# Memory rows turned in the mix's output stage, key products first, query norm folded into the score scale

## The edit

The memory's norm, turn and split move from the cross attention into the mix's output stage, where the four transposes stand between the two weight blocks, and both of its blocks use banks 0 to 3. The cross attention takes the key product first, then turns x, then query and value. The query rows are no longer multiplied by their inverse norm; the inverse norm times the score factor is the scale with which the scores leave PSUM. The query and key transposes both stand after the value product. The first four tiles of the output weights are rounded ahead of attention. The buffer z is given back before the mix's output stage.

```diff
-def mix_out(k, y):
+def mix_out(k, y, mh, ml):
...
             def _(e):
                 e.dma_start(g[:, :], k.at("g_out")).then_inc(g_loaded, 16)
+                e.dma_start(gm[:, :], k.at("g_mem")).then_inc(mem_loaded, 16)
+                e.dma_start(mem[:, :, :], k.i["mem"][0].rearrange("(t p) d -> p t d", p=P)).then_inc(mem_loaded, 16)
                 stream.load(e)
...
                 stream.round_block(e, 0, pe_jobs, stream.SPLIT)
-                stream.round_block(e, 1, pe_jobs)
+                norm_scalar(e, mems, mjunk[:, :], mss, mms, mem_squared, mem_to_root, mem_rooted, loads=[(0, mem_loaded, 32)])
+                stream.round_block(e, 1, pe_jobs, 0, stream.SPLIT)
+                for n in range(4):
+                    high_part(e, MEM_AT + n, k, quarter(mh, n // 2, n % 2), pe_jobs, mem_highs)
+                stream.round_block(e, 1, pe_jobs, stream.SPLIT)
...
-                for b in range(2):
-                    stream.multiply(e, b, hh, hl, False, owners, freed, pe_jobs)
+                stream.multiply(e, 0, hh, hl, False, owners, freed, pe_jobs)
+                for n in range(4):
+                    t, half = n // 2, n % 2
+                    bank_free(e, MEM_AT + n, owners, freed)
+                    e.wait_ge(mem_rows, t + 1)
+                    transpose_job(e, k.bank[(MEM_AT + n) % 8], [memn[:, t, (half * 4 + q) * P:(half * 4 + q + 1) * P] for q in range(4)],
+                                  k.ident[:, :], pe_jobs)
+                stream.multiply(e, 1, hh, hl, False, owners, freed, pe_jobs)
...
-def cross_attention(k):
+def cross_attention(k, mh, ml):
...
-        units = [Unit([(qT[:, 2 * h + a, t * P:(t + 1) * P], kT[:, h, a, :]) for a in range(2)], MT, XD ** -0.5, None, None,
+        units = [Unit([(qT[:, 2 * h + a, t * P:(t + 1) * P], kT[:, h, a, :]) for a in range(2)], MT, qr[:, NH * t + h:NH * t + h + 1], None, None,
...
-                        [(k.at(("xa_wq", "xa_wk", "xa_wv", "xa_wo")[b // 2]).rearrange("(k p) n -> p k n", p=P), b % 2 * 512, 512,
-                          firsts[b], MT if 2 <= b < 6 else TT) for b in range(8)])
+                        [(k.at(("xa_wk", "xa_wq", "xa_wv", "xa_wo")[b // 2]).rearrange("(k p) n -> p k n", p=P), b % 2 * 512, 512,
+                          firsts[b], counts[b]) for b in range(8)])
...
             def _(e):
-                norm_scalar(e, src, v_tok[:, 0, :], ss, ms, squares_ready, to_root, rooted, loads=[(TT, mem_loaded, 64)])
                 stream.round_first(e, pe_jobs)
-                for n in range(n_norm):
-                    high_part(e, n, k, turned[n], pe_jobs, highs)
-                stream.round_block(e, 0, pe_jobs, stream.SPLIT)
+                for t in range(TT + 1):
+                    if t < TT:
+                        if t:
+                            e.wait_ge(squares_ready, t)
+                        e.activation(v_tok[:, 0, :], src[t], ACT.Square, accum_out=ss[:, t:t + 1]).then_inc(squares_ready, 1)
+                        stream.round_block(e, 0, pe_jobs, stream.SPLIT + t, stream.SPLIT + t + 1)
+                    if t:
+                        e.wait_ge(to_root, t)
+                        e.activation(ms[:, t - 1:t], ms[:, t - 1:t], ACT.Sqrt).then_inc(rooted, 1)
...
+                    if b == 1:
+                        for n in range(8):
+                            high_part(e, X_FIRST + n, k, quarter(hh, n // 2, n % 2), pe_jobs, highs)
+                        stream.round_block(e, 2, pe_jobs, stream.SPLIT)
...
             @block.vector
...
-                head_norm(q_tok, TT, 0, 1)
...
+                e.wait_ge(q_rooted, 2)
+                e.reciprocal(qr[:, 0:NH * TT], st[:, 0:NH * TT]).then_inc(done, tl.one())
+                e.wait_ge(done, tl.n)
+                e.tensor_scalar(qr[:, 0:NH * TT], qr[:, 0:NH * TT], XD ** -0.5, None, ALU.mult).then_inc(done, tl.one())
...
             @block.tensor
             def _(e):
+                for b in range(2):
+                    stream.multiply(e, b, mh, ml, False, owners, freed, pe_jobs)
+                for n in range(8):
                     t, half = n // 2, n % 2
...
-                e.wait_ge(vector_freed, n_norm)
-                for b in range(6):
-                    h, l = (hh, hl) if b < 2 else (mh, ml)
+                e.wait_ge(vector_freed, 8)
+                for b in range(2, 6):
+                    h, l = (hh, hl) if b < 4 else (mh, ml)
                     stream.multiply(e, b, h, l, False, owners, freed, pe_jobs)
-                    if b == 3:
-                        e.wait_ge(heads_ready, TT)
-                        for n in range(8):
-                            bank_free(e, q_heads + n, owners, freed)
-                            transpose_job(e, k.bank[(q_heads + n) % 8], [q_tok[:, t, n * P:(n + 1) * P] for t in range(TT)],
-                                          k.ident[:, :], pe_jobs)
-                e.wait_ge(heads_ready, TT + MT)
+                for n in range(8):
+                    bank_free(e, Q_HEADS + n, owners, freed)
+                    transpose_job(e, k.bank[(Q_HEADS + n) % 8], [q_tok[:, t, n * P:(n + 1) * P] for t in range(TT)],
+                                  k.ident[:, :], pe_jobs)
+                e.wait_ge(heads_ready, MT)
```

More of the change, by code:

```diff
@@ L995, in mixers @@
         k.section_ends()
-def mix_out(k, y):
+def mix_out(k, y, mh, ml):
     nc = k.nc
     g_loaded, squares_ready, to_root, rooted, rows_ready, pe_jobs, vector_freed, vec, highs = k.sems[:9]
-    owners = ["V"] * 16
+    mem_loaded, mem_squared, mem_to_root, mem_rooted, mem_rows, mem_highs = k.sems[16:22]
+    MEM_AT = 12
+    owners = ["V"] * 20
     freed = {"V": vector_freed}
@@ L1012, in mix_out @@
         w_out = k.at("w_out").rearrange("(k p) n -> p k n", p=P)
-        stream = Stream(k, "o_w", c, k.sems[9:16], [(w_out, b * 512, 512, 8 + 4 * b, 4) for b in range(2)])
+        stream = Stream(k, "o_w", c, k.sems[9:16], [(w_out, b * 512, 512, 8 + 8 * b, 4) for b in range(2)])
+        gm, mem, memn = k.sb("o_gm", [P, DM], ctx=c), k.sb("o_mem", [P, MT, DM], ctx=c), k.sb("o_memn", [P, MT, DM], ctx=c)
+        mjunk = k.sb("o_mjunk", [P, DM], ctx=c)
+        mss, mms, mrs = (k.sb(n, [P, 8], ctx=c) for n in ("o_mss", "o_mms", "o_mrs"))
+        mems = [mem[:, t, :] for t in range(MT)]
         yv = y[:, :, :, :].rearrange("p t m d -> p (t m) d")
@@ L1063, in _ @@
                     low_part(e, n, k, quarter(hh, n // 2, n % 2), quarter(hl, n // 2, n % 2), highs, n + 1, vector_freed)
-                for n in range(8, 16):
-                    b, t = (n - 8) // TT, (n - 8) % TT
+                norm_vector(e, vec, tl, mems, [gm[:, :]] * MT, memn, mss, mms, mrs, mem_squared, mem_to_root, mem_rooted, mem_rows,
+                            loads=[(0, mem_loaded, 32)])
+                for n in range(8, 20):
+                    if n // 4 == MEM_AT // 4:
+                        q = n - MEM_AT
+                        low_part(e, n, k, quarter(mh, q // 2, q % 2), quarter(ml, q // 2, q % 2), mem_highs, q + 1, vector_freed)
+                        continue
+                    b, t = (n - 8) // 8, (n - 8) % 8
                     e.wait_ge(pe_jobs, n + 1)
@@ L1077, in _ @@
                 e.wait_ge(vector_freed, 8)
-                for b in range(2):
-                    stream.multiply(e, b, hh, hl, False, owners, freed, pe_jobs)
+                stream.multiply(e, 0, hh, hl, False, owners, freed, pe_jobs)
[6 more added lines that the diff above has]
+                stream.multiply(e, 1, hh, hl, False, owners, freed, pe_jobs)
         k.section_ends()
-def cross_attention(k):
+def cross_attention(k, mh, ml):
     nc = k.nc
-    g_loaded, mem_loaded, squares_ready, to_root, rooted, rows_ready, pe_jobs, vector_freed, scalar_freed, vec, \
+    g_loaded, gains_loaded, squares_ready, to_root, rooted, rows_ready, pe_jobs, vector_freed, scalar_freed, vec, \
         s_ready, p_ready, sink_ready, q_root, q_rooted, heads_ready, highs = k.sems[:17]
-    tiles = MT + TT
-    n_norm = 2 * tiles
-    owners = ["V"] * n_norm + ["A"] * (2 * TT + 2 * MT) + ["V"] * 8 + ["A"] * (2 * MT) + ["V"] * NH
+    K_FIRST, X_FIRST, Q_FIRST, V_FIRST, Q_HEADS, K_HEADS = 0, 4, 12, 20, 24, 32
+    base = K_HEADS + NH
+    owners = ["A"] * 4 + ["V"] * 8 + ["A"] * 12 + ["V"] * 12
     freed = {"V": vector_freed, "A": scalar_freed}
[L1094 to L1098, removed]
     with ExitStack() as c:
@@ L1101, in sb @@
             return k.sb("x_" + name, shape, dt, ctx=c)
-        g, gm, gq, gk = sb("g", [P, DM]), sb("gm", [P, DM]), sb("gq", [P, 2]), sb("gk", [P, 2])
-        mem = sb("mem", [P, MT, DM])
-        xn = sb("xn", [P, tiles, DM])
+        g, gq, gk = sb("g", [P, DM]), sb("gq", [P, 2]), sb("gk", [P, 2])
+        xn = sb("xn", [P, TT + 1, DM])
         hh, hl = sb("hh", [P, KT, SEQ], F32R), sb("hl", [P, KT, SEQ], F32R)
         ss, ms, rs = sb("ss", [P, 8]), sb("ms", [P, 8]), sb("rs", [P, 8])
```

(99 more changed lines are left out.)

## What the kernel has to compute

```python
for l in range(DEPTH):                      # DEPTH = 2, x is 512 x 1024
    ...                                     # four mixers give y, 512 x 1024
    y = rms_norm(y.reshape(B, L, N_MIXERS, GROUP_W), g_out[l]...).reshape(B, L, D)
    x = x + y @ w_out[l]
    x = x + memory_cross_attention(rms_norm(x, g_xa[l]), rms_norm(mem, g_mem[l]), ...)
    x = x + peer_ffn(rms_norm(x, g_ffn[l]), ...)

def memory_cross_attention(h, m, wq, wk, wv, wo, g_q, g_k):   # m is 256 x 1024, 4 heads of 256
    q = rms_norm((h @ wq).reshape(B, L, XA_HEADS, XA_DIM), g_q)
    k = rms_norm((m @ wk).reshape(B, M, XA_HEADS, XA_DIM), g_k)
    v = (m @ wv).reshape(B, M, XA_HEADS, XA_DIM)
    s = jnp.einsum('blhd,bmhd->bhlm', q, k) * (XA_DIM ** -0.5)
    p = jax.nn.softmax(s, axis=-1)
    return jnp.einsum('bhlm,bmhd->blhd', p, v).reshape(B, L, D) @ wo
```

## Baseline

| | |
|---|---|
| median of the timed runs | 4473.63 us |
| the profiled execution, and its span | 4473.44 us, 4471.7 us |
| mean granted TensorE clock | 0.966 |
| TensorE matmul busy | 4146.2 us (93%) |
| VectorE, ScalarE, GpSimd busy | 2617.4, 1514.7, 2073.7 us |
| rounding waits for used-up slots of the cross attention's ring, both layers | 172.4 us in 82 waits |
| longest wait of TensorE for a low weight part there | 3.0 us |

### Its profile

The page is one execution under the profiler, slowest core; times in us unless marked ns, Lnnn a source line. Parts: engine busy times, 40 slices in busy tenths (PEclk is TensorE's granted clock), DMA queues, the critical chain, the costliest instruction groups (busy, mean ns, idle before and its releaser), DMA issues. The chain is left out here.

```text
span 4471.7 us, 57627 instructions
## 1 busy us (share of the span) xinstructions
PE 4146.2 (93%) x18760; PEld 3373.6 (75%) x18760; DVE 2617.4 (59%) x5086; ACT 1514.7 (34%) x2741; POOL 2073.7 (46%) x1274
## 2 busy tenths in 40 slices
PE   7777889999999999999977778899999999999999
PEld 5355777878888788888863567778788887888887
DVE  6773422877686455555576635228776864555554
ACT  3243333434333322222232433334343343222222
POOL 7502533646555544444374035336465565444443
PEclk9998999999999999999988889999999999999999
DMA  3102224465574866666431022244665748666664
GB/s 110 38 1 90 95 69 137 144 203 175 167 214 142 257 195 190 194 193 192 132 97 33 12 83 90 75 140 149 197 189 154 216 144 256 193 195 190 195 190 139
DMA packets 504914, 656.66 MB, mean 147 GB/s; under 512 B 293856, under 2 KB 299104, under 8 KB 501600
## 3 DMA queue, kind: packets, MB, share of 16 engines
q1 hardware_dynamic: 203616, 519.45, 36.3%
q10 hardware_dynamic: 301056, 134.24, 10.9%
HBM read 508.88 MB, written 144.70 MB: 146 GB/s over the span
## 5 line engine op out<-in xcount | busy, mean ns | idle before, releaser
L1758 DVE TENSOR_TENSOR t_hots<-t_stages,t_hots 128x512 fp32r<-128x512 f32 x256 | 618.8, 2417 | 604.5 <-ACT t_hots L1572 604.5
L1611 POOL TENSOR_TENSOR t_ul<-t_u,t_uh 128x1024 fp32r<-128x1024 f32 x252 | 609.1, 2418 | 579.5 <-ACT t_uh L1513 579.5
L1783 PE MATMUL bank<-h_high,t_uh 128*128 128x512 f32 x2048 | 805.7, 393 | 27.8 <-POOL t_ul L1611 13.6
L1783 PE MATMUL bank<-h_low,t_uh 128*128 128x512 f32 x2048 | 803.1, 392 | 0.0
L1783 PE MATMUL bank<-h_high,t_ul 128*128 128x512 f32 x2048 | 799.8, 391 | 0.0
L1825 PE MATMUL bank<-t_v_early,t_hots 128*128 128x512 f32 x3072 | 710.9, 391 | 12.5 <-DVE t_hots L1758 12.5
L1825 PE MATMUL bank<-h_high,t_hots 128*128 128x512 f32 x3072 | 706.7, 389 | 0.0
L1825 PEld LDWEIGHTS bank<-t_v_early,t_hots 128*128 128x128 f32 x3072 | 579.3, 189 | 134.1 <-DVE t_hots L1758 13.4
L1825 PEld LDWEIGHTS bank<-h_high,t_hots 128*128 128x128 f32 x3072 | 576.6, 188 | 119.7
L1628 POOL TENSOR_TENSOR t_v_early<-t_stages,t_v_early 128x1024 fp32r<-128x1024 f32 x128 | 306.2, 2392 | 393.3 <-ACT t_v_early L1568 393.3
L1628 POOL TENSOR_TENSOR h_high<-t_stages,h_high 128x1024 fp32r<-128x1024 f32 x128 | 307.7, 2404 | 379.9 <-ACT h_high L1568 379.9
(11 more groups left out here) (388 smaller groups left out, 6172.7 us busy)
## 6 DMA issues: line engine op xcount, KB each, us to landing
t_u<-in_peer_u SPq DMA_DIRECT2D x256, 512.0 KB, 3.6
t_stages<-in_peer_v SPq DMA_DIRECT2D x256, 512.0 KB, 4.1
acts<-t_act ACTq DMA_DIRECT2D x256, 256.0 KB, 3.1
gates<-t_stages ACTq DMA_DIRECT2D x128, 512.0 KB, 5.7
t_stages<-acts SPq DMA_DIRECT2D x256, 256.0 KB, 4.3
t_stages<-gates SPq DMA_DIRECT2D x256, 256.0 KB, 4.5
p_w_raw<-in_peer_wq SPq DMA_DIRECT2D x64, 256.0 KB, 3.1
m_w_raw<-in_w_in SPq DMA_DIRECT2D x48, 256.0 KB, 2.7
```

Source lines behind the costliest of these rows:

```text
L1611: e.tensor_tensor(ul[:, n % 2, :, :], u[:, n % 2, :, :], uh[:, n % 2, :, :].bitcast(F32), ALU.subtract).then_inc(u_split, 1)
L1758: e.tensor_tensor(al[:, s, :], a_in[:, s, :], ah[:, s, :].bitcast(F32), ALU.subtract).then_inc(act_split, 1)
L1783: mm = e.matmul(k.bank[n % 2][:, :], a[:, n % 2, q, :], b[:, q, :], start=(q == 0 and m == 0), stop=(q == KT - 1 and m == 2))
```

## Timing with the edit

The kernel needs nearly the same time, 0.26% less.

The changed kernel takes 4462.76 us, median of nine runs (4461.43 to 4472.10), against 4475.66 us before (nine runs). The ratio is 0.9974 with a 95% interval of 0.9962 to 0.9986: 6 to 17 us faster. The forecast was 4446 us, 28 us faster. The profiled execution took 4467.8 us, 5 us over the median, with a span of 4466.0 us.

The account below looks back on a forecast made before the run. TensorE was taken to set the time while weights feed it, its standing between products being the cost. 15 - 6.5 - 1 + 13 - 5.5 + 3 - 4 = 14 us a layer, 28 for two, gave 4446 us, range 4433 to 4461.

Parts of the forecast that it names:

- The strongest way to slower: Key product tied to GpSimd's weight tiles stays at half clock: some 17 us more a layer, 4480 us; slower 0.02.
- The first product earlier: Between mix and first cross product: with memory rows ready, the key product needs weights alone, starting near 415; gains 15 us a layer.
- The turn of x behind the key product: After the key product: turning the rows of x, by the eight low parts and their lead, costs about 6.5 us a layer.
- The cold clock: In the cross attention's products: an allowance of 1 us a layer lost to a cold clock.
- The query norm's stall: Between products: the 6.7 us wait and the 6.5 us of transposes after it go, gaining 13 us a layer.
- The transposes behind the value product: Before attention: query and key transposes leave about 8.5 us standing in place of 3, costing 5.5 us a layer.
- The output weights rounded ahead: Before the output product: TensorE's longest wait for a low part goes, gaining 3 us a layer.
- The mix's cost: In the mix: four transposes, a short wait for banks and 1.5 MB ahead of its weights cost about 4 us a layer.

## Afterwards

### Why the prediction was right in its direction and wrong in its size

The forecast was 4446 us, with a range of 4433 to 4461, and a chance of 0.93 that the kernel gets faster. It got faster, by 13 us in place of 28, and ended at 4462.76 us, just outside the range. The strongest way to slower that was named, a key product at half clock through all 96 matmuls, did not come: only its first twelve steps were slow, and it took 26.2 us.

The main cause of the measured gain is that the query norm left the chain between products. With that one part alone, in the old order, the kernel took 4456.3 us against 4478.66, which is more than the whole change gains; with the query rows multiplied again inside the changed kernel it took 4478.31 us, and the gain was gone. What took half of the possible gain away is the new order, key product first: the same two ideas in the old order took 4448.2 us, where the whole change took 4463.79 us on the same chip. The prediction did count the order's costs (x turned behind the key product, a cold clock, transposes behind the value product), at 13 us a layer; priced in the same way they were 16.2 us, of which the query transposes' 3.4 us stay in any order. It never weighed them against what the order buys.

Not all of these 15.6 us are shown to be the order's. In both layers the output product ran 1.6 us longer in the changed kernel, by matmuls at half clock that the kernel before also had. And in each of the changed kernel's two profiles VectorE met GpSimd once in an expert section, told in the last section, which the kernel with the order kept did not.

Point by point, first layer, forecast and measured:

- The first product earlier, forecast 15 us: the gap fell from 24.35 to 10.45 us, 13.9 us. Right. What the sum did not ask is what the old order would have given: with only the memory's work gone from the head, and x turned first, the gap is 16.8 us. Key first buys 6.4 us of the 13.9, and it is paid for with the turn of x, the second cold start and the transposes behind the value product below.
- The turn of x behind the key product, forecast 6.5 us: 8.0 us (446.33 to 454.33). ScalarE takes up the first high part only at 448.77, 2.4 us after the first transpose, after the last rounding of weights and two copies of the key rows. Mis-sized by 1.5 us.
- The cold clock, forecast 1 us: the key product took 26.2 us in place of 24.2, and its granted clock was 0.90, where it was 1.00 when it followed the query product. Its first twelve steps are 0.43 us each, which is the 1.2 GHz level (0.51 granted in the first 5.3 us), and those behind them 0.23 us, the 2.4 GHz level (1.00 granted). The query product did not become warm for that: it follows 4.3 us of idle time and starts with twelve steps of 0.43 us, where there were seven, and took 46.0 us against 45.1. So among the three products one cold start became two, and the two terms together are 2.9 us in place of 1. Mis-sized by 1.9 us.
- The query norm's stall, forecast 13 us: 14.2 us went (499.66 to 513.85, the wait, the transposes partly at half clock, with 0.61 granted over the stretch, and a wait of 1.0 us for a bank). But the value product grew from 22.3 to 24.0 us. Net 12.5, right within 1 us.
- The transposes behind the value product, forecast minus 5.5: 8.5 us in place of 3.2, minus 5.3. Right, and a cost of the order: with the query transposes between key and value product, where they take 3.4 us at full clock, it stays 3.2 us, so 1.9 of the 5.3 us are the order's.
- The output weights rounded ahead, forecast 3 us: 0.5 us. This is the step that failed by most of its size. The 3.0 us wait for a low weight part was read from the view of waits as if nothing else held TensorE there. Before, the low parts of the attention output (x_hl, 4.87 us on VectorE from 575.35) ended at 580.2 and the first low weight part at 580.6; with the weights ready ahead, those low parts are the wait. With the lead taken out of the changed kernel the gap is 3.0 us, with it 2.5 (2.54 <-DVE x_hl in its row).
- The mix's cost, forecast 4 us: 1.9 us (62.0 to 63.9 us from its first transposes to its last matmul), which is the four transposes and nothing more. The 1.5 MB ahead of its weights and the wait for banks cost nothing that shows. Forecast too dear by 2.1 us.

Attention, 0.6 us longer, and the output product, 0.2 us, were not in the sum. Together: 13.9 - 8.0 - 2.0 - 0.9 + 12.5 - 5.3 + 0.5 - 1.9 - 0.8 = 8.0 us, and 16.5 us for both layers by the traces, in place of 28. So the sum failed by the sizes of its terms. One of them was misread: the wait for a low weight part, whose end another input held nearly as long. The others did what was forecast, at other sizes. The misses are the lead of the output weights (2.5 us too much), the cold starts (1.9 us too little), the turn of x (1.5 us too little) and the first gap (1.1 us too much), of which the mix gave 2.1 us back. That some of them offset each other is luck. The range was too narrow for that many small terms, and for runs that themselves spread over 10 us. By the medians the gain is 12.9 us; what stands between that and the 16.5 us of the traces lies outside these stretches, and the profiled executions differ there by 10.8 us.

The Trainium skill, page "TensorE: Matmul & The Clock Gate", section "What's actually happening", has the clock set by how busy TensorE has been recently. This trace agrees: the key product after an idle time of 10.45 us and the query product after one of 4.3 us both began at 0.43 us a matmul, while the key product directly behind the query product, as before, ran at a granted 1.00.

### What to carry to other kernels

Take the parts of a change one by one, and against each other: here the fold of the query norm alone gained 22 us, the memory's move was a gain of its own, and the third part, the order that seemed to go with them, took back half (4463.79 us in place of 4448.2). Work that is moved behind the first product is not hidden by it when the next product needs it; it opens a second gap (8.0 us here), with a second cold start. A wait that a view puts down to one releaser is worth only the distance to the next one that ends (0.5 us of 3.0 here): look at what else ends within a microsecond before counting it.

### What the runs showed of the hardware

In the profiled execution of the changed kernel the expert section of the first layer took 8 us more than before (1625.8 against 1617.8 us between its first transposes and those of the next layer). The last step of VectorE's chain that selects the experts met a GpSimd instruction. The timeline of DVE of the changed kernel:

```profile
812.86 0.20 DVE L1732 RECIPROCAL t_esum<-t_esum 128x8 f32<-128x8 f32 x1
813.10 2.21 DVE L1734 TENSOR_TENSOR t_sel<-t_ex,t_esum 128x128 f32<-128x128 f32 x1
```

Its timeline of POOL and of PE at the same time:

```profile
812.82 2.34 POOL L1635 TENSOR_TENSOR t_ul<-t_u,t_uh 128x1024 fp32r<-128x1024 f32 x1 [3.01 <-ACT t_uh L1537]
```

```profile
815.37 0.90 PE L1818 MATMUL bank<-ident,t_sel 128*128 128x128 f32 x3 [4.20 <-DVE t_sel L1734]
815.92 0.78 PE L1807 MATMUL bank<-h_high,t_uh 128*128 128x512 f32 x1
816.49 0.63 PE L1807 MATMUL bank<-h_low,t_uh 128*128 128x512 f32 x1
```

Before, no GpSimd instruction ran at that point (the nearest ran from 812.81 to 815.21):

```profile
816.03 0.29 DVE L1710 TENSOR_TENSOR t_sel<-t_ex,t_esum 128x128 f32<-128x128 f32 x1
```

The step took 2.21 us in place of 0.29 and ended 0.15 us after GpSimd's. TensorE waited 4.2 us for it and came back at 0.43 us a matmul (0.75 granted over the next 9.7 us). That the 8 us are all due to this is not shown.

The second profile of the changed kernel has no such step in the first layer, where the section took 1618.4 us, but it has one in the second, with the same wait of 4.2 us behind it:

```profile
3035.04 2.19 DVE L1734 TENSOR_TENSOR t_sel<-t_ex,t_esum 128x128 f32<-128x128 f32 x1
```

```profile
3034.74 2.34 POOL L1635 TENSOR_TENSOR t_ul<-t_u,t_uh 128x1024 fp32r<-128x1024 f32 x1 [3.03 <-ACT t_uh L1537]
```

The kernel without the lead of the output weights has one too, in the first layer. So three of the eight traces show the event, once each: both of the changed kernel and that of the kernel without the lead. The other five do not (the kernel before, the fold alone, the norm put back, the memory side put back, the order kept). Where it comes differs between executions of one kernel. The three executions that show it took 4467.8, 4467.97 and 4470.04 us; the changed kernel's medians are 4462.76 and 4463.79 us. So it can be part of why single executions lie 10 us apart, and part of what the changed kernel loses against the kept order; how often it comes in runs without a profile, and whether the change makes it likelier, stays open.

The Trainium skill, page "SBUF — State Buffer", section "SBUF: two separate sides", has VectorE and GpSimd share one pair of ports: when a VectorE instruction with two inputs in SBUF and a GpSimd instruction that reads SBUF meet, whichever starts first keeps the pair for its whole length. The trace agrees: the step above reads two tiles, began 0.28 us after GpSimd's instruction and lasted 2.21 us, to just behind its end.
